# Half of the second-key one-hot matrices of an encoder's dense gate matrix on GpSimd

## The diff under test

The first two of each batch's four `e2` matrices stay on VectorE, the last two are made by GpSimd with the same instruction. TensorE waits for both engines. GpSimd's loop takes each batch's one-hots and then the gathers of the slots that the schedule puts after that batch.

```diff
+        s_ep = sem("s_ep")
...
                 o = claim(("gm", q))
                 pe.wait_ge(s_e, q + 1)
+                pe.wait_ge(s_ep, q + 1)
...
-                    for k in range(TB):
+                    for k in range(TB // 2):
                         ins = dve.tensor_scalar(e2[:, q % 2, k, :], iota[:], idxT[:, tt, 1, t0 + k:t0 + k + 1], idxT[:, tt, 2, t0 + k:t0 + k + 1],
                                                 ALU.is_equal, ALU.mult)
                     ins.then_inc(s_e, 1)
...
-            for _ in experts():
+            def one_hots():
+
+                wait_free(pool, *[("gt", tt) for tt in range(DENSE)])
+                for q in range(NBATCH):
+                    tt, t0 = divmod(q * TB, P)
+                    if q >= 2:
+                        wait_full(pool, ("gm", q - 2))
+                    for k in range(TB // 2, TB):
+                        ins = pool.tensor_scalar(e2[:, q % 2, k, :], iota[:], idxT[:, tt, 1, t0 + k:t0 + k + 1], idxT[:, tt, 2, t0 + k:t0 + k + 1],
+                                                 ALU.is_equal, ALU.mult)
+                    ins.then_inc(s_ep, 1)
+                    yield
+
+            slots = experts()
+            for g in range(1, GROUPS):
+                for _ in range(sum(SLOTS[g - 1])):
+                    next(slots)
+            for n, _ in zip(SLOTS[GROUPS - 1], one_hots()):
+                for _ in range(n):
+                    next(slots)
+            for _ in slots:
                 pass
```

## The computation

```python
e_idx = take(i1, ci // 16) * 128 + take(i2, ci % 16)      # (token, head, 16): first key, second key
gates = softmax(top_s)
u  = take(u_tab, e_idx);  a = einsum('cd,chkd->chk', xn, u)
w  = gates * gelu(a)
vv = take(v_tab, e_idx);  out = einsum('chk,chkd->cd', w, vv)
y  = rmsnorm(h + out)
```

## The kernel as it stood

| | |
|---|---|
| time, median of 3 | 3473.46 us (3472.63 to 3478.38) |
| profiled execution | 3469.68 us, span 3467.9 us |
| TensorE busy | 2818.7 us, 81% |
| VectorE busy | 2509.7 us, 72% |
| ScalarE busy | 669.0 us, 19% |
| GpSimd busy | 1752.3 us, 51% |
| HBM traffic | 327 GB/s over the span |

### Its profile

The page is one execution under the profiler, slowest core; times in us unless marked ns, Lnnn a source line. Parts: engine busy times, 40 slices in busy tenths (PEclk is TensorE's granted clock), DMA queues, the critical chain, the costliest instruction groups (busy, mean ns, idle before and its releaser), DMA issues. The chain is left out here.

```text
span 3467.9 us, 35596 instructions
## 1 busy us (share of the span) xinstructions
PE 2818.7 (81%) x11359; PEld 1923.5 (55%) x11359; DVE 2509.7 (72%) x5177; ACT 669.0 (19%) x1386; POOL 1752.3 (51%) x1540
## 2 busy tenths in 40 slices
PE   7877788784988887887888878566989889888993
PEld 6776567562566545443466655255656555555651
DVE  3317786698598775899897679997666666666667
ACT  2411441111245210201253111142100000000000
POOL 0000556553565665556655655633556556556565
PEclk9988899997999998999998999787999999999996
DMA  5254879996997899998988998878999999999997
GB/s 178 92 194 141 315 251 399 411 341 215 324 330 258 325 395 379 330 319 293 338 297 298 401 379 311 293 269 297 403 406 406 408 405 398 408 405 405 409 409 282
DMA packets 318005, 1137.24 MB, mean 328 GB/s; under 512 B 32963, under 2 KB 64987, under 8 KB 300668
## 3 DMA queue, kind: packets, MB, share of 16 engines
q0 software_dynamic: 221184, 805.40, 62.7%
q1 hardware_dynamic: 96636, 329.57, 24.7%
HBM read 1104.96 MB, written 29.88 MB: 327 GB/s over the span
## 5 line engine op out<-in xcount | busy, mean ns | idle before, releaser
L1670 POOL DMA_INDIRECT ubuf<-in_peer_u_dram,idx x768 | 889.2, 1158 | 1242.3 <-DVE a L1573 656.2
L1670 POOL DMA_INDIRECT vbuf<-in_peer_v_dram,idx x768 | 862.9, 1124 | 450.9 <-issue 208.8
L1573 DVE CUSTOM_DVE_ANT_0 ubuf<-ubuf,xn 128x1024 f32<-128x1024 f32 x768 | 934.2, 1221 | 187.6 <-DMA ubuf<-in_peer_u_dram,idx 181.2
L1594 DVE SCALAR_TENSOR_TENSOR hcur<-vbuf,w,hcur 128x1024 f32<-128x1024 f32 x556 | 714.7, 1285 | 199.7 <-DMA vbuf<-in_peer_v_dram,idx 197.7
L1002 PE MATMUL ps<-vbuf,diag 128*128 128x512 f32 x848 | 464.3, 680 | 190.2 <-DMA vbuf<-in_peer_v_dram,idx 178.3
L1002 PEld LDWEIGHTS ps<-vbuf,diag 128*128 128x128 f32 x848 | 169.8, 216 | 402.4 <-DMA vbuf<-in_peer_v_dram,idx 253.8
L968 PE MATMUL ps<-qxT,wbuf 128*128 128x256 f32 x1376 | 319.4, 386 | 46.5 <-DMA wbuf<-in_peer_v_dram 45.0
L968 PEld LDWEIGHTS ps<-qxT,wbuf 128*128 128x128 f32 x1376 | 266.9, 194 | 122.2 <-DMA wbuf<-in_peer_v_dram 48.3
L976 PE MATMUL ps<-wbuf,arena 128*128 128x512 f32 x520 | 240.4, 606 | 26.3 <-DVE arena L1566 26.3
L887 PE MATMUL ps<-gwide,wbuf 128*128 128x256 f32 (+2 forms) x1024 | 245.0, 395 | 2.7 <-ACT oT L1125 2.7
L928 PE MATMUL ps<-qxT,wbuf 128*128 128x256 f32 (+2 forms) x1024 | 238.4, 388 | 5.3 <-DMA gwide<-in_skt_dram 5.3
(11 more groups left out here) (191 smaller groups left out, 3287.6 us busy)
## 6 DMA issues: line engine op xcount, KB each, us to landing
wbuf<-in_wpk_dram SPq DMA_DIRECT2D x114, 1024.0 KB, 8.0
wbuf<-in_ut_dram SPq DMA_DIRECT2D x86, 512.0 KB, 7.2
wbuf<-in_peer_v_dram SPq DMA_DIRECT2D x86, 512.0 KB, 9.6
kv<-in_ut_dram SPq DMA_DIRECT2D x42, 512.0 KB, 6.9
kv<-in_peer_v_dram SPq DMA_DIRECT2D x42, 512.0 KB, 9.4
ubuf<-in_peer_u_dram,idx POOLq DMA_INDIRECT x768, 8.5
vbuf<-in_peer_v_dram,idx POOLq DMA_INDIRECT x768, 8.7
g_scratch<-kv SPq DMA_DIRECT2D x11, 1024.0 KB, 5.4
```

Of the source, the lines that this page charges most:

```text
L1573: dve.tensor_tensor_reduce(ubuf[n % NU][:], ubuf[n % NU][:], xn[:, b, :], 1.0, 0.0, ALU.mult, ALU.add, a16[:, n // TOPK % 2, k:k + 1]).the ...
L1594: dve.scalar_tensor_tensor(out=h, in0=vbuf[n % NV][:], scalar=w16[:, n // TOPK % 2, n % TOPK:n % TOPK + 1], in1=h, op0=ALU.mult, op1=ALU.a ...
L1670: pool.indirect_dma_start(rows[n % ring][:], None, table[:, :], bass.IndirectOffsetOnAxis(indices[:, n:n + 1], 0)).then_inc(landed[n % rin ...
```

## On the chip

The kernel now needs 2.7% more time.

| | before | after |
|---|---|---|
| time, median | 3474.97 us | 3567.85 us (3566.78 to 3574.91) |
| ratio | | 1.0271, 95% interval 1.0253 to 1.0289 |
| span of the profiled execution | 3467.9 us | 3565.8 us |
| batch stage | 2231 to 2396, 165 us | 2236 to 2484, 248 us |
| VectorE busy in the batch stage | 150.9 us | 120.9 us |

(Before, the median is now over the runs made beside the changed kernel too.) The change is 93 us slower. The batch windows in the table grew by 83 us. Their edges are rounded, and the changed kernel's last products end only at 2489.5 us. From the first `e1` matrix to the end of the last product the stage took 164.9 us before (2230.95 to 2395.86) and 250.9 us after (2238.59 to 2489.5), 86 us more. The two profiled spans differ by 98 us; the other 12 us lie outside the stage, 8 ahead of it and 4 behind it, and one profile of each kernel cannot explain them.

A forecast was written before the change was run, and what follows sets the result against it. VectorE bounds the batch stage before; after the change, late gathers stretch each five-batch cycle from 12.8 to about 16.5 us, adding 47 us over 12.8 cycles with nothing taken back: 3522 us, range 3492 to 3562.

The forecast's parts named there:

- VectorE is the limit of the batch stage before: Batch stage, 2231 to 2396 us: VectorE's four groups add up to 163.9 us of 165; the change halves L1556's 72.1 us.
- Gathers lose their lead and rows arrive late: Batch stage: GpSimd's gathers now wait for batch q-2's product; about 2.5 us of lead against 6.0 us to land.
- One stall in five batches: Batch stage: the second slot of a pair is gathered while VectorE stands at the first, so one stall remains.
- One five-batch cycle takes 16.5 us: Batch stage, dot to dot: 7.7 us VectorE, 1.1 TensorE, about 1 one-hots, 1.1 gather, 5 to 6 landing; before 12.8.
- The forecast's other case: Batch stage: if one GpSimd one-hot takes 1 us rather than 0.5, the second slot stalls too, adding 86 us.
- Nothing takes it back: Block stage after the batch stage: DMA engines stay at 405 GB/s; only five rows of each kind can be fetched ahead.

The follow-up runs named there:

- e2: Not a run: a buffer of the kernel, holding the one-hot matrices, four for each batch; the change makes two of the four on GpSimd.
- e1: Not a run: matrices in the kernel's code; the first one marks the start of the batch stage, 2230.95 us before and 2238.59 after.

## Looking back

### Why the prediction had the direction and the stall right and the length of the cycle wrong

The main cause of the 93 us is that GpSimd runs one program in order. The change put the one-hots, each with a wait for the product two batches back, among the gathers of expert rows. GpSimd lost its lead of up to five slots, and VectorE stood 87.5 us waiting for u rows and 14.6 us for v rows in a stage of 248 us (165 before). With VectorE making all four `e2` matrices again and only the wait left in GpSimd's program, the kernel took 3549 us, 71 us above the kernel before; with the same wait and gathers issued two slots earlier it took 3478 us, no difference (ratio 1.0003, 0.9989 to 1.0016). There is a second cost, large enough to hold the stage on its own: with two of four one-hots on GpSimd and the gathers issued two slots earlier, the kernel still took 3540 us, 61 us above, so only 28 of the 93 us came back, and GpSimd was busy for 204 of the stage's 220 us. The two overlap, so they do not add up to 132 us. Both had to be eased to get most of the loss back: with one of four on GpSimd alone the kernel took 3557 us, and with the early gathers as well 3494 us.

The forecast was 3522 us with a range of 3492 to 3562; the kernel took 3568. Point by point:

- "VectorE is the limit of the batch stage before": held in the main. The 163.9 us of 165 are a sum of groups that overlap a little, and the engine's own busy time was 150.9 us, with 12.5 us of waiting for products. Its busy time fell from 150.9 to 120.9 us there, about as the halved instruction says, and not one microsecond of it reached the end.
- "Gathers lose their lead and rows arrive late": held, and shown by undoing it (3549 us with the wait alone, 3478 us with the gathers two slots earlier as well).
- "One stall in five batches": held. The stage has 13 waits for a u row of 5.5 to 8.0 us and four of less than 1 us. In one five-batch cycle of the timeline the first slot waited 6.34 us for its u row and the second 0.97 us, and the next first slot 5.75 us.
- "One five-batch cycle takes 16.5 us": this step failed. It takes 19.6 us on average (251 us from the first `e1` matrix to the last product, over 12.8 cycles), and 18.42 us in the cycle that was read. The largest mis-sized term is the one-hots on the chain. They were taken as two at 0.5 us, 1 us in all, and no run or row stood behind the 0.5; six follow one another there, 7.14 us in all, or 1.19 us each (998 ns on average over the stage). The product on TensorE that GpSimd waits for was taken as 1.1 us and is 2.15 us here. It is 8.5 us in a cycle of the kernel where nobody makes the last two matrices, where the products queue behind the v rows that TensorE adds. On the other side the forecast counted two slots and three batches of VectorE, 7.7 us, of which only one slot and one batch, 3.80 us, lie on the chain; the others run beside GpSimd's one-hots. Gather and landing were taken as 6.1 to 7.1 us and took 5.17. So 3.80 + 2.15 + 7.14 + 5.17, with 0.16 of issue, is the 18.42 us of that cycle. The terms were further off than their sum: errors of 6.1 and 1.1 us one way and of 3.9 and 1.4 us the other partly cancelled, and that 16.5 came as near as it did is luck.
- The forecast had no term for a late v row. VectorE waited for one 7 times, 14.6 us in all, or 1.1 us a cycle on average; the cycle that was read has no such wait, which is about what it lacks of 19.6 us.
- Nor did the forecast ask whether GpSimd has time for its own work. GpSimd was busy for 180.5 us of the 248 us window, more than the whole stage of 165 us before. With the gathers two slots earlier this alone held the stage.
- The forecast's other case, 86 us if a one-hot takes 1 us, had the right size of the one-hot (998 ns) and came within 7 us of the 93, by luck. Its reason, a second stall per cycle, is not what happened; the longer row of one-hots delays the gather behind the one large stall. It should have been the centre, since no row priced the instruction on that engine.
- "Nothing takes it back": held. The block stage moves 406 GB/s after as 405 before.

A one-hot of 128 elements takes 781 ns at least on GpSimd, against about 280 ns on VectorE (four in 1.11 us before the change). The Trainium skill (GPSIMD Engine Reference, 3.1 "Elementwise — side-by-side cycle accounting") gives about 1.8 cycles per element at 1.2 GHz as the best case of a tight loop; for 128 elements that would be 192 ns, an estimate from that page, before dispatch. The trace's 781 ns is four times that; with one size measured, it stays open how much of it is a fixed cost.

### What to carry to other kernels

Before moving work to an engine, ask what else stands in that engine's program and how far ahead of its consumers it runs; a wait that ties it to the consumer's progress removes prefetch, and this costs even if the moved work is free. If work must be mixed in, issue the prefetches earlier. Here two slots, about 12.8 us before the change against a landing of 6.0 us, made the wait free; one slot was not tried. Then check the engine's occupancy with the moved instruction's own duration, which had to be measured.

### What the runs showed of the hardware

GpSimd's one-hots depend on what VectorE does. In the changed kernel four took 3.13 us (0.78 each) while VectorE stood still; beside VectorE's batches and dot product six took 7.14 us (1.19 each), and the first of these six, which began during a dot product, is the longest of the stage, 2256 ns. With gathers two slots earlier and two of four on GpSimd, the mean was 1186 ns, in the changed kernel 998: 128 of them cost 150.9 us instead of 126.9. One of the long ones of that run, with what VectorE did in the meantime (timeline, 2343.2 to 2344.2 us):

```profile
2341.99 1.22 DVE L1575 CUSTOM_DVE_ANT_0 ubuf<-ubuf,xn 128x1024 f32<-128x1024 f32 x1
2342.30 2.61 POOL L1696 TENSOR_SCALAR arena<-iota,arena 128x128 f32<-128x128 f32 x1
...
2343.13 0.09 DVE L1575 DVE_READ_ACCUMULATOR2_ANT a<- 128x1 f32 x1
2343.13 1.28 DVE L1596 SCALAR_TENSOR_TENSOR hcur<-vbuf,w,hcur 128x1024 f32<-128x1024 f32 x1
```

The one-hot began during the dot product and ended 0.5 us after the row addition, which is 1.83 us more than the 0.78 us of one with VectorE idle. All 13 one-hots that met such an addition took 2.60 to 2.61 us. Gathers are held too: in the changed kernel the u gather that was issued during the dot product at 2344.50 took 1.69 us, the ones before and after it 1.03.

The Trainium skill (SBUF — State Buffer, "SBUF: two separate sides") says that the two engines share one port pair, which whoever starts first holds for its whole instruction, VectorE also with two inputs in SBUF against a GpSimd instruction that reads SBUF. The traces agree for one direction. The dot product and the row addition read two inputs from SBUF; in the four kernels with one-hots on GpSimd 47 one-hots began during a dot product, and each ended 0.66 us or more after it. For the other direction they show little: the dot product above began while the one-hot before it still ran (1.22 us from 2341.09), directly behind VectorE's own last instruction, and took its usual 1.22 us (1213 ns on average before the change); with one in four and early gathers a dot product took up to 1.31 us. VectorE's `e2` matrix, which has one tensor as its input, did get longer, from 343 to 423 ns with one in four on GpSimd and early gathers; what held it was not tried.

TensorE, idle for about 8 us per cycle, took 3.76 us for sixteen small matmuls where eight took 1.13 us later in the same cycle. The mean granted clock over the batch stage was 0.72, against 0.80 before, which lies between the two levels of 1.2 and 2.4 GHz (0.5 and 1.0), nearer to the lower than before. But the products as a whole hardly got longer, 336 ns on average against 331, since the kernel before the change has slow first products as well (sixteen in 3.38 us after 2.84 us of idle time). So the clock is a small part of the 93 us.
